# Two neighbouring weight chunks per transfer, in a ring of 14 slots

**Trace summary.** The page is one execution under the profiler, slowest core; times in us unless marked ns, Lnnn a source line. Parts: engine busy times, 40 slices in busy tenths (PEclk is TensorE's granted clock), DMA queues, the critical chain, the costliest instruction groups (busy, mean ns, idle before and its releaser), DMA issues.

```text
span 538.0 us, 11571 instructions; the slowest of 8 cores (7.0 to 538.0 us)
## 1 busy us (share of the span) xinstructions
PE 495.4 (92%) x5351; PEld 182.4 (34%) x5351; DVE 327.2 (61%) x234; ACT 49.7 (9%) x129; POOL 15.2 (3%) x29
## 2 busy tenths in 40 slices
PE   4899999999999999999796998799999999889895
PEld 3453356656533333232131221124333332222221
DVE  1021005302982479399377858759779599999963
ACT  3111013300200330100010010001000010000001
POOL 3000130000100000000000000000000000000000
PEclk9989999999999999999999999999999999999999
DMA  7999999999999979999998999789999999999911
GB/s 285 416 421 373 345 420 415 414 364 325 343 408 412 400 279 421 414 420 420 415 380 315 381 403 390 247 289 376 414 417 420 421 420 421 420 420 422 421 82 62
DMA packets 29616, 199.49 MB, mean 371 GB/s; under 512 B 3515, under 2 KB 3725, under 8 KB 8960
## 3 DMA queue, kind: packets, MB, share of 16 engines
q1 hardware_dynamic: 28368, 195.57, 91.6%
q0 software_dynamic: 1056, 2.96, 1.6%
q10 hardware_dynamic: 144, 0.22, 0.1%
HBM read 197.24 MB, written 1.50 MB: 369 GB/s over the span
## 4 chain that ended last, share of the span: by engine, by line
PE 52%; DMA 44%; DVE 1%; SPq 1%; issue 1%; ACT 0%
PE ps L618 41%; DMA ring<-in_weights 40%; PE ps L613 5%; DMA ring<-in_narrow 4%; PE ps L578 2%; PE ps L532 2%; DVE part_a L875 1%; SPq L336 1%; PE ps L769 0%; PE ps L753 0%; PE ps L758 0%; PE ps L589 0%; PE ps L732 0%; DVE y_sb L1016 0%; DVE zg L860 0%
## 5 line engine op out<-in xcount | busy, mean ns | idle before, releaser
L618 PE MATMUL ps<-ring,xf 128*32 128x512 f32 (+1 forms) x1976 | 203.6, 559 | 19.2 <-DMA ring<-in_weights 16.8
L618 PEld LDWEIGHTS ps<-ring,xf 128*32 128x32 f32 x1976 | 59.7, 109 | 156.6 <-issue 100.0
L618 PE MATMUL ps<-ring,h_op 128*32 128x512 f32 x896 | 100.4, 594 | 7.5 <-DMA ring<-in_weights 7.5
L875 DVE SCALAR_TENSOR_TENSOR part_b<-ring,h_op,part_b 128x2048 f32<-128x2048 f32 x38 | 87.7, 2348 | 6.6 <-DMA ring<-in_weights 6.6
L618 PE MATMUL ps<-ring,xt 128*32 128x256 f32 x1536 | 88.9, 389 | 2.3 <-DMA ring<-in_weights 2.3
L875 DVE SCALAR_TENSOR_TENSOR part_a<-ring,xf,part_a 128x2048 f32<-128x2048 f32 (+1 forms) x36 | 76.2, 2170 | 7.1 <-DMA ring<-in_weights 6.5
L875 DVE SCALAR_TENSOR_TENSOR part_b<-ring,xf,part_b 128x2048 f32<-128x2048 f32 (+1 forms) x34 | 71.8, 2160 | 9.3 <-DMA ring<-in_weights 8.0
L618 PEld LDWEIGHTS ps<-ring,xt 128*32 128x32 f32 x1536 | 49.4, 112 | 38.2 <-issue 5.1
L618 PEld LDWEIGHTS ps<-ring,h_op 128*32 128x32 f32 x896 | 27.0, 109 | 78.7 <-issue 43.7
L618 PE MATMUL ps<-ring,mix 128*32 128x512 f32 x336 | 37.0, 593 | 0.0
L613 PE MATMUL ps<-ring,xt 128*32 128x512 f32 x224 | 28.1, 595 | 0.0
(11 more groups left out here) (141 smaller groups left out, 179.7 us busy)
## 6 DMA issues: line engine op xcount, KB each, us to landing
ring<-in_weights SPq DMA_DIRECT2D x160, 1024.0 KB, 26.6
ring<-in_narrow SPq DMA_DIRECT2D x32, 768.0 KB, 21.3
x_q<-in_x_in SPq DMA_DIRECT2D x1, 1024.0 KB, 19.2
x_q<-in_x_in SPq DMA_DIRECT2D x1, 768.0 KB, 5.1
bias<-bias_rows POOLq DMA_DIRECT2D x2, 384.0 KB, 10.3
gain<-in_gains POOLq DMA_DIRECT2D x1, 768.0 KB, 16.0
out_y_q<-y_sb SPq DMA_DIRECT2D x3, 256.0 KB, 2.0
kc<-in_cache_k POOLq DMA_DIRECT2D x1, 256.0 KB, 6.9
```

Of the source, the lines that this page charges most:

```text
L618: mm = nc.tensor.matmul(acc(s_, g)[GN * j:GN * j + GN], operand(s_, g, k), ring[:, c % RING, at:at + n], start=opens, stop=k == last and n ...
L875: nc.vector.scalar_tensor_tensor(out=into, in0=ring[:, c % RING, 0:n], scalar=x, in1=into, op0=ALU.mult, op1=ALU.add).then_inc(summed, 1)
```

**Old kernel.**

| what | before |
|---|---|
| median of 3 runs | 537.27 us |
| the profiled execution's own time | 539.79 us |
| its span (slowest core, core 1) | 538.0 us |
| spans of cores 3, 5, 7 | 507.9, 508.4, 509.5 us |
| TensorE matmul busy, core 1 | 495.4 us, 92% |
| VectorE busy, core 1 | 327.2 us, 61% |
| DMA packets, core 1 | 29616, 199.49 MB, mean 371 GB/s |
| chain that ended last | TensorE 52%, DMA 44% |
| wide chunk, issue to landing, median | 26.6 us |
| mean granted TensorE clock, cores 1, 3, 5, 7 | 0.995, 0.997, 0.996, 0.992 |

**Reference program.**

```python
xn = rms_norm(hp, norm_pre_mix[l])
q, k, v, gb, gc, hc = split_proj(xn @ w_in[l])
a = swa_prompt(q, k, v, attn_sinks[l], bias_band, mask_band)
u = gc * hc
u_ext = jnp.pad(u, ((0, 0), (CONV_WIDTH - 1, 0), (0, 0)))
c = gb * causal_conv(u_ext, conv_w[l], L)
mix = jnp.concatenate([a, c], axis=-1) @ w_out[l]
hp = hp + rms_norm(mix, norm_post_mix[l])
hp = hp + rms_norm(swiglu(rms_norm(hp, norm_pre_ffn[l]), w_gate[l], w_up[l], w_down[l]),
                   norm_post_ffn[l])
# swiglu: (silu(x @ wg) * (x @ wu)) @ wd;  D_MODEL 2048, D_FF 5632
```

**Patch.** The ring gets 14 slots instead of 13. Chunks 0 to 5 and the last two stay single transfers; all others go out in pairs (c even, c + 1), one transfer with rows of twice the length (16 KB; 12 KB for the narrow ones) that fills two neighbouring slots, from a weight tensor packed in pairs on the host. A pair has one semaphore count, so neither chunk of it may be used until both have landed, and it is issued once chunk c - 13 (and all before it) is done with. To make room, the sigmoid, the gated product and the final product share the one tile `gated`, with the waits changed to match, and `zg` and `hp` are placed over tiles of the early stages.

```diff
-RING = 13
+RING = 14
+SINGLE_FIRST, SINGLE_LAST = 6, 2
+LEADS = [c for c in range(CHUNKS) if c % 2 == 0 or c < SINGLE_FIRST or c >= CHUNKS - SINGLE_LAST]
...
-        ring, e = place("ring", [P, RING, SLOT], e)
+        ring, e = place("ring", [P, RING * SLOT], e)
...
-        sig, late = place("sig", [P, 3, ROW], late)
         gated, late = place("gated", [P, 3, ROW], late)
-        htok, late = place("htok", [P, 3, ROW], late)
+        zg, late = place("zg", [P, 3, ROW], late)
+        hp, late = place("hp", [P, 3, ROW], late)
...
+        def lead_of(c):
+            return c if c in LEADS else c - 1
+        def landed_by(c):
+            return 16 * sum(1 for i in LEADS if i <= c and i % RING == lead_of(c) % RING)
+        def slot_of(c):
+            at = lead_of(c) % RING * SLOT + (c - lead_of(c)) * QUADS * PER[SET_OF[c]] * WIDTH[SET_OF[c]]
+            return ring[:, at:at + QUADS * PER[SET_OF[c]] * WIDTH[SET_OF[c]]]
...
-                for c in range(CHUNKS):
+                for c in LEADS:
...
-                    if c >= RING:
-                        sp.wait_ge(chunk_used, c - RING + 1)
-                        if c - RING in SUMMED:
-                            sp.wait_ge(summed, summed_by(c - RING))
-                    if c in NARROW:
-                        n = WIDTH[SET_OF[c]] * QUADS
-                        sp.dma_start(ring[:, c % RING, 0:n], narrow[NARROW.index(c)]).then_inc(landed[c % RING], 16)
-                    else:
-                        sp.dma_start(ring[:, c % RING], weights[WIDE.index(c)]).then_inc(landed[c % RING], 16)
+                    upto = c if c + 1 in LEADS or c + 1 == CHUNKS else c + 1
+                    if upto >= RING:
+                        sp.wait_ge(chunk_used, upto - RING + 1)
+                        if summed_by(upto - RING):
+                            sp.wait_ge(summed, summed_by(upto - RING))
+                    n = QUADS * PER[SET_OF[c]] * WIDTH[SET_OF[c]]
+                    at, size = c % RING * SLOT, n * (upto + 1 - c)
+                    rows, i = (narrow, NARROW.index(c)) if c in NARROW else (weights, WIDE.index(c))
+                    from_ = i % 2 * n
+                    sp.dma_start(ring[:, at:at + size], rows[i // 2, :, from_:from_ + size]).then_inc(landed[c % RING], 16)
...
                         if i:
-                            act.wait_ge(gated_ready, 3 * (i - 1) + g + 1)
-                        nc.scalar.activation(sig[:, g, 0:n], acc(S_FF + 2 * i, g), ACT.Sigmoid, scale=scale_of(N_HP, g)).then_inc(sig_ready, 1)
+                            act.wait_ge(h_t, 3 * (i - 1) + g + 1)
+                        nc.scalar.activation(gated[:, g, 0:n], acc(S_FF + 2 * i, g), ACT.Sigmoid, scale=scale_of(N_HP, g)).then_inc(sig_ready, 1)
...
-                pe.wait_ge(landed[c % RING], 16 * (c // RING + 1))
+                pe.wait_ge(landed[lead_of(c) % RING], landed_by(c))
...
-                    dve.wait_ge(landed[c % RING], 16 * (c // RING + 1))
+                    dve.wait_ge(landed[lead_of(c) % RING], landed_by(c))
...
+    by_set = [a.reshape(-1, 2, P, a.shape[2]).transpose(0, 2, 1, 3).reshape(-1, P, 2 * a.shape[2]) for a in by_set]
```

More of the change, by code:

```diff
@@ L123, in build_program @@
         mix, e = place("mix", [P, KT, 3 * GN], e)
-        zg, e = place("zg", [P, 3, ROW], e)
-        hp, e = place("hp", [P, 3, ROW], e)
         kc, e = place("kc", [P, NS, KV], e)
@@ L612, in products @@
                             at = i * 2 * KV
-                            mm = nc.tensor.matmul(acc(s_, g), operand(s_, g, k), ring[:, c % RING, at:at + 2 * KV],
+                            mm = nc.tensor.matmul(acc(s_, g), operand(s_, g, k), slot_of(c)[:, at:at + 2 * KV],
                                                   start=k == 0, stop=k == last)
@@ L617, in products @@
                             at = (i * QUADS + j) * n
-                            mm = nc.tensor.matmul(acc(s_, g)[GN * j:GN * j + GN], operand(s_, g, k), ring[:, c % RING, at:at + n],
+                            mm = nc.tensor.matmul(acc(s_, g)[GN * j:GN * j + GN], operand(s_, g, k), slot_of(c)[:, at:at + n],
                                                   start=opens, stop=k == last and not (g == C and S_FF <= s_ < S_DOWN),
@@ L825, in _ @@
                                 for k in range(n // P):
-                                    mm = turned(ps[:, H_BANK[g], P * k:P * k + P], htok[:, g, P * k:P * k + P])
+                                    mm = turned(ps[:, H_BANK[g], P * k:P * k + P], gated[:, g, P * k:P * k + P])
                                 mm.then_inc(h_t, 1)
@@ L871, in sums @@
                         if k == SUMMED_K[s_][0]:
-                            nc.vector.tensor_scalar(into, ring[:, c % RING, 0:n], x, None, ALU.mult).then_inc(summed, 1)
+                            nc.vector.tensor_scalar(into, slot_of(c), x, None, ALU.mult).then_inc(summed, 1)
                         else:
                             dve.wait_ge(summed, summed_by(c) - NS + t - 1)
-                            nc.vector.scalar_tensor_tensor(out=into, in0=ring[:, c % RING, 0:n], scalar=x, in1=into,
+                            nc.vector.scalar_tensor_tensor(out=into, in0=slot_of(c), scalar=x, in1=into,
                                                            op0=ALU.mult, op1=ALU.add).then_inc(summed, 1)
@@ L997, in _ @@
                         nc.vector.scalar_tensor_tensor(out=gated[:, g, 0:n], in0=acc(S_FF + 2 * i, g), scalar=scale_of(N_HP, g),
-                                                       in1=sig[:, g, 0:n], op0=ALU.mult, op1=ALU.mult).then_inc(gated_ready, 1)
+                                                       in1=gated[:, g, 0:n], op0=ALU.mult, op1=ALU.mult).then_inc(gated_ready, 1)
                     dve.wait_ge(folded, 2 * i + 1)
@@ L1003, in _ @@
                         dve.wait_ge(gated_ready, 3 * i + g + 1)
-                        if i:
-                            dve.wait_ge(h_ready, 3 * (i - 1) + g + 1)
-                        nc.vector.scalar_tensor_tensor(out=htok[:, g, 0:n], in0=acc(S_FF + 2 * i + 1, g), scalar=scale_of(N_HP, g),
+                        nc.vector.scalar_tensor_tensor(out=gated[:, g, 0:n], in0=acc(S_FF + 2 * i + 1, g), scalar=scale_of(N_HP, g),
                                                        in1=gated[:, g, 0:n], op0=ALU.mult, op1=ALU.mult).then_inc(htok_ready, 1)
@@ L1076 @@
     by_set = [chunks_of(part, s) for s, part in enumerate(parts)]
-    weights = np.concatenate([a for a in by_set if a.shape[2] == SLOT])
-    narrow = np.concatenate([a for a in by_set if a.shape[2] < SLOT])
+    by_set = [a.reshape(-1, 2, P, a.shape[2]).transpose(0, 2, 1, 3).reshape(-1, P, 2 * a.shape[2]) for a in by_set]
+    weights = np.concatenate([a for a in by_set if a.shape[2] == 2 * SLOT])
+    narrow = np.concatenate([a for a in by_set if a.shape[2] < 2 * SLOT])
     gains = [np.asarray(g)[0] for g in (norm_pre_mix, norm_post_mix, norm_pre_ffn, norm_post_ffn)]
```

**Effect.** Slower: a run takes 0.72% more time than it did.

| what | before | after |
|---|---|---|
| median, first comparison (6 runs each) | 538.43 us | 542.17 us |
| ratio to before, first comparison | | 1.0072, 95% interval 1.0039 to 1.0106 |
| median, later comparison (22 and 12 runs) | 540.03 us | 541.73 us |
| ratio to before, later comparison | | 1.0029, 95% interval 0.9999 to 1.0059 |
| span of core 1, profiled execution | 538.0 us | 540.2 us |

The kernel became slower, by 0.7% in the first comparison; in a later one the same two kernels differ by 0.3%, and the interval just reaches no difference. The ratios, and the mean spans given with the experiments, leave out two slow runs, over 1.5% above the fastest of their kernel (one of the changed kernel, one of that with the pairs sent in halves), so a ratio is not exactly the quotient of the medians beside it.

The account below looks back on a forecast made before the run. Core 1 sets the time, bound by TensorE early and then by DMA with slow transfers. 537.3 + 1.5 (start) + 2.4 (end) - 4 (packets) = 537, with some relief 536 us; range 512 to 542.

Parts of the forecast that it names:

- Two chunks' wait at the end: Last four chunks, TensorE busy 9.65 us without a gap: the first now lands with its neighbour, 2.4 us later.
- the sum: Forecast total for the kernel: 537.3 + 1.5 + 2.4 - 4 = 537 us.
- Fewer packets: Behind 236 us, where core 1 waits for DMA: about 0.07 us per transfer, halved over 115 or so chunks, saves about 4 us.
- its row: Profile row cited for core 3's rates: 417 GB/s with narrow chunks against 420 or 421 with wide ones.
- A stall of 1.5 us at the start: TensorE wants chunk 6 at 30.9 us, its pair lands at about 32.5: 1.5 us, where TensorE sets the pace afterwards.
- The fourteenth slot: Ring of 14: gives nearly nothing, because a pair is issued when its first chunk would have been.
- Longer rows relieve core 1's slow transfers: Core 1 from 280 us: somewhat relieved, 536 us; if the number of packets causes the slow transfers, near 512 us.
- The starting point: Time of the kernel before from which the forecast summed its terms: 537.3 us.

**Why the prediction was wrong.**

The forecast was 536 us, no change, in a range of 512 to 542 us; the kernel took 542.17 us, 0.7% more than before, 0.2 us outside the range. Core 1 sets the time; cores 3, 5 and 7, called quiet here, run the same program and end some 30 us earlier. On core 1 the last of the sixteen parts of each weight transfer lands late, by 17 to 28 us around chunks 93 to 122, before and after the change.

**The main cause of the slower time is the landing of the last pair.** Chunks 188 and 189 go out as one transfer, and the 9.65 us of TensorE work that end the weights can't begin until both are there. In the profiled executions this stretch begins at 520.96 us instead of 518.74, though chunk 189 landed as early as before (510.5 us after chunk 0, against 510.7). With the last twelve chunks put back to single transfers, and nothing else, the time fell from 541.73 to 537.48 us on the same chip, to 0.9948 of the kernel before; the rest of the change is a gain.

**Two chunks' wait at the end, forecast 2.4 us: right in kind, the mechanism that decided.** Taken away at the price of five more transfers, it gave back 1.9 us on the quiet cores, close to what the sum has (2.4 less 0.07 for each of the five), and 4.2 us in the time. The 2 us that are over on core 1 stay open.

**Fewer packets, forecast 4 us: the step that failed.** The price was right: about 0.07 us a transfer, read from 417 against 420 GB/s, was 1.9 us for 26 transfers on the quiet cores when chunks 80 to 131 were sent singly. (The forecast's 0.07 goes with 421 GB/s for wide chunks; with the 420 that its row shows, its own sum gives 0.05 and 3 us in all, still too much.) But the forecast booked it in full on core 1 for every chunk behind 236 us, and about half of it arrived. From the landing of chunk 131 to that of chunk 189 core 1 took 132.5 us against 134.4 before, 1.9 us less and close to the 2.0 us that 29 transfers fewer should save. From chunk 85 to chunk 131 it took 122.4 and 123.6 us in the two profiled executions of the changed kernel, against 119.1 before, where core 3 went down from 106.1 to 104.4. The times agree as far as their scatter lets them. Chunks 80 to 131 sent singly left the time where it was (541.36 against 541.73 us). With pairs kept but sent in two halves with short rows, it rose by only 2.4 us, from 541.73 to 544.10 us, or 0.8 by the two kernels' ratios to the kernel before, which is not clear of the scatter, while the quiet cores lost 4.1.

Why nothing was saved before chunk 131 is read from the traces and not tested. It looks as if the one late part sets core 1's landings there, whatever the length of a transfer: in the eight kept traces chunk 131 landed 373.9 to 378.0 us after chunk 0 where this stretch is in pairs, and 375.5 to 379.1 us where it is in single chunks.

**A stall of 1.5 us at the start: the stall is there, but by the traces it is off the path on core 1.** TensorE fell 0.9 us behind there and 2.6 us on core 3 (32.41 us plus 2.80 before the first transposes, against 27.23 plus 5.39). Core 1's transfers were not held back by it: counted from the landing of chunk 0, chunk 73 landed 1.3 us and chunk 81 1.1 us sooner than before. No experiment put the start back alone, so this is read, not tested.

**The fourteenth slot, forecast next to nothing: not contradicted.** The forecast spoke of pairs, and no run has pairs in 13 slots. In single chunks with 14 slots the time was 0.999 of before, but the other three cores gained 2.6 us. Pairs with short rows put the quiet cores at 512.3 us against 506.3; that a pair must find two slots free explains this in part, but how much of it was not separated.

**Longer rows relieve core 1's slow transfers, the step from 537 down to 536 and the reason for a range down to 512 us: not seen.** For chunk 97 its one late part trailed by 23.5 us before the change and by 25.1 and 19.0 after. The range was stretched on this side for an event that no row had shown, and was 0.2 us short on the other.

**The clock, which the forecast left out, does not explain it.** In the changed kernel's slow stretch core 1's granted clock was 0.91 against 1.00 before, and TensorE waited longer at a time for a landing (up to 4.1 us against 1.7). In the chain, 24 multiplications right behind a wait for a landing took 4.48 us there, and 2.78 at the same place before. But with twelve single chunks at the end the clock fell to 0.91 in the same stretch, and that kernel is the fastest measured here.

**The starting point** was 537.27 us, from three runs; six gave 538.43. That is 1.2 us of the miss by itself.

Put together from the medians of the experiments, all against the same kernel before: fourteenth slot and moved tiles -0.5 us (539.48 against 540.01), pairing +4.6 us (544.10 against 539.48), long rows -2.4 us (541.73 against 544.10), which makes +1.7 us. Of the +4.6, the end accounts for 2.1 us by arithmetic and for up to 4.2 by the run with single chunks there. The first comparison had +3.7 us (542.17 against 538.43). Its interval and that of the later one overlap, and no run says where the other 2 us belong.

**What to carry to other kernels.**

In this kernel larger transfers paid by the number of transfers saved where the queue was the limit. They cost one transfer's granularity wherever a consumer is waiting for the first piece: above all at the end, where what is still to be computed behind the last landings has nothing to hide it. Taper the sizes back down before the end, and far enough: four single chunks left TensorE with the backlog of the last pairs, twelve worked it off. When one core sets the time of eight, read its landings by themselves: what bought four microseconds on the others was worth about half on the one that counts.

**What the runs showed of the hardware.**

The last of the sixteen parts of core 1's transfers falls behind the other fifteen from about chunk 33 on, by up to 28.3 us (chunk 106 of the changed kernel), and is still 8 to 11 us late at chunk 187. It did so in every kernel whose parts were read, and core 1 ended 23 us or more after the other working cores in every run. Cores 3, 5 and 7 run the same program; there the last part trails by 3.2 us at most and mostly by under 1.5. Median time from issue to landing in the stretch 240 to 400 us, core 1 before, then core 1 after, then core 3 after:

```profile
ring<-in_weights SPq DMA_DIRECT2D x32, 1024.0 KB, 31.6
```

```profile
ring<-in_weights SPq DMA_DIRECT2D x15, 2048.0 KB, 36.2
```

```profile
ring<-in_weights SPq DMA_DIRECT2D x22, 2048.0 KB, 16.1
```

What holds this part back is open. The Trainium skill, DMA: Bandwidth & Descriptors, section Latency and other measured facts, says that two of a core's sixteen DMA engines are usually slower than the others in traces, with a cause that it calls a best guess and ties to transfers issued from GpSimd. Here it is one part on one core out of four that issue the same transfers, so if that rule plays a part it can't be the whole cause; which engine carried the part was not read, nor whether it was the same part each time.

The cost of a transfer beyond its bytes was steady: between 240 and 320 us core 3 moved 420 or 421 GB/s with rows of 8 KB and 426 to 428 with 16 KB in every kernel. These runs change rows and transfers together, so how the 0.07 us divide between the eight rows of a part and its semaphore increment is not shown.
